# Eight own-token projection blocks moved ahead of the first norm in a hybrid attention layer

### What is the reference?

```python
h = rmsnorm(h_res, norm1_g[l])          # x * rsqrt(mean(x*x) + eps) * g
proj = h @ w_in[l]                      # D_MODEL = 1024 rows
(fq, fk, fv, f_logit, gq, gk, gv, b_logit, a_logit, gz, gate_logit) = jnp.split(proj, IN_SPLIT, axis=-1)
...
y_a = fox_attention(fq, fk, fv, log_f).reshape(B_, L, FOX_W) @ w_branch_a[l]
...
o_b = gated_delta_rule(gq, gk, gv, beta, g)
o_b = rmsnorm(o_b, gdn_norm_g[l]) * jax.nn.silu(gz)
gates = jax.nn.sigmoid(gate_logit).reshape(B_, L, N_BRANCH, D)
mixed = gates[:, :, 0] * y_a + gates[:, :, 1] * y_b
h_res = h_res + mixed @ w_out[l]
# second norm, causal depthwise-conv gated MLP
```

### Which lines change?

- Eight own blocks (`fq` 0 to 3 and `gq` 0 to 3) are computed ahead of `first`. They need only x times the norm's gain, which GpSimd now multiplies; the norm's factor of each token is applied by VectorE as a group of four blocks leaves PSUM (`own_take`), for all own blocks. ScalarE keeps the tanh of z and the gates, from SBUF.
- The weights of own blocks 0 to 3 are now loaded ahead of those of kv block 0, own 4 ahead of kv 1, own 5 to 7 behind it.
- The sums of the norm (`n1_sum`) come behind own 0 and 1 on TensorE; `first` behind own 7.
- From kv block 1 to 15 one own block is placed per kv block; from 16 on as before.
- Own products stream 96 columns in place of 66 or 70; the surplus is overwritten or not read.
- TensorE begins with 36 products of ones.
- The parameters are loaded by the queue of x, ahead of it; ScalarE no longer waits for them before the squares.

```diff
@@ -91,8 +94,10 @@
 
-    steps = [("split", 0), ("split", 1), ("first", 0), ("stat_in", 0)]
     own = [("own", i) for i in range(len(OWN_UNITS))]
+    steps = [("warm", 0)] + own[0:2] + [("n1_sum", 0)] + own[2:4] + [("split", 0), own[4], ("split", 1)] + own[5:EARLY_OWN]
+    steps += [("first", 0), ("own_take", 0), ("own_take", 1), ("stat_in", 0)]
+    own = own[EARLY_OWN:]
     side = []
@@ -137,7 +142,7 @@
                     steps.append(("split", u + 1))
-            if u and (q == 1 or (q == 3 and u % 2)):
+            if u and (q == 1 or (q == 3 and u >= len(KV) - 8 and u % 2)):
                 own_step()
@@ -247,7 +252,8 @@
         ring = sb(ctx, "ring", [P, RING, UNIT])
-        h_own = sb(ctx, "h_own", [P, KD, Q_IN])
+        h_own_flat = sb(ctx, "h_own", [P, KD * Q_IN + WIDE - OWN])
+        r_own = sb(ctx, "r_own", [P, 2, Q_IN])
         gate = [sb(ctx, f"gate{s}", [P, KD, OWN]) for s in range(2)]
...
@@ -493,6 +500,7 @@
         def _(sp):
+            sp.dma_start(prm[:], params).then_inc(sem("params_loaded"), 16)
             for i in range(X_PARTS):
@@ -546,15 +554,19 @@
         def _(pool):
-            pool.dma_start(prm[:], params).then_inc(sem("params_loaded"), 16)
-            pool.wait_ge(sem(f"x_loaded{X_PARTS - 1}"), 16)
+            for i in range(X_PARTS):
+                pool.wait_ge(sem(f"x_loaded{i}"), 16)
+            pool.wait_ge(sem("params_loaded"), 16)
+            gains = prm[:, PARAM["norm1"]:PARAM["norm1"] + KD].unsqueeze(2).broadcast_to([P, KD, Q_IN])
+            nc.gpsimd.tensor_tensor(h_own[:], x_in[:, :, QI0:], gains, ALU.mult).then_inc(sem("pool_start"), 1)
             pool.dma_start(cst[:], consts).then_inc(sem("const_loaded"), 16)
             pool.dma_start(sel_raw[:], selects).then_inc(sem("selects_loaded"), 16)
-            nc.gpsimd.memset(v_tok[64:TP, :, :], 0.0).then_inc(sem("v_tok_zeroed"), 1)
-            pool.wait_ge(sem("v_tok_zeroed"), 1)
+            pool.wait_ge(sem("pool_start"), 1)
+            nc.gpsimd.memset(v_tok[64:TP, :, :], 0.0).then_inc(sem("pool_start"), 1)
+            pool.wait_ge(sem("pool_start"), 2)
             for rows in (n_hl, g_hl, b_hl):
-                nc.gpsimd.memset(rows[2 * R_GRP:P, :].bitcast(F32), 0.0).then_inc(sem("rows_zeroed"), 1)
-            pool.wait_ge(sem("rows_zeroed"), 3)
+                nc.gpsimd.memset(rows[2 * R_GRP:P, :].bitcast(F32), 0.0).then_inc(sem("pool_start"), 1)
+            pool.wait_ge(sem("pool_start"), 5)
             def solve_after(j):
@@ -626,7 +638,13 @@
 
-            def first(_):
+            def warm(_):
+
+                pe.wait_ge(sem("ones"), 1)
+                for _ in range(WARM_PRODUCTS):
+                    nc.tensor.matmul(ps[:, 7, 0:P], ones[:], ones[:], start=True, stop=True)
+
+            def n1_sum(_):
 
@@ -634,6 +652,8 @@
 
+            def first(_):
+                pe.wait_ge(sem("n1_rooted"), 2)
                 pe.wait_ge(sem("small_lo"), 1)
@@ -656,10 +676,11 @@
 
-            def own_products(out, unit, x, tiles, at=0):
-                for k in range(tiles):
-                    mm = nc.tensor.matmul(out, unit_tile(unit, at + k), x[:, k, :], start=(k == 0),
-                                          stop=(k == tiles - 1))
+            def own_products(out, unit, first):
+                for k in range(KD):
+                    at = k * Q_IN + first
+                    mm = nc.tensor.matmul(out, unit_tile(unit, k), h_own_flat[:, at:at + WIDE], start=(k == 0),
+                                          stop=(k == KD - 1))
                 return mm
@@ -667,10 +688,13 @@
                 wait_loaded(pe, ("own", i))
+                if i == 0:
+                    pe.wait_ge(sem("ones"), 1)
+                if i == 0:
+                    pe.wait_ge(sem("pool_start"), 1)
                 wide = OWN_UNITS[i][0] == "gq"
                 w = Q_IN if wide else OWN
-                own_products(ps[:, 4 + group % 2, j * w:(j + 1) * w], ("own", i), h_own[:, :, Q_IN - w:], KD
-                             ).then_inc(UNIT_USED, 1)
+                own_products(ps[:, 4 + group % 2, j * w:j * w + WIDE], ("own", i), Q_IN - w).then_inc(UNIT_USED, 1)
 
...
@@ -1054,7 +1078,6 @@
             def first(_):
-                act.wait_ge(sem("params_loaded"), 16)
                 for k in range(KD):
@@ -1063,6 +1086,7 @@
                 nc.scalar.copy(small_hi[:], small_raw[:]).then_inc(sem("small_hi"), 1)
+                act.wait_ge(sem("params_loaded"), 16)
                 for half in range(2):
@@ -1071,7 +1095,6 @@
                     act.wait_ge(sem("n1_h"), k + 1)
-                    nc.scalar.copy(h_own[:, k, :], h32[:, k % 2, QI0:])
                     nc.scalar.copy(h_hi[:, k, HALO:], h32[:, k % 2, :]).then_inc(sem("n1_hi"), 1)
@@ -1166,18 +1189,15 @@
                 what, j = OWN_UNITS[group * BANK_BLOCKS]
-                act.wait_ge(UNIT_USED, (group + 1) * BANK_BLOCKS)
+                if group not in TANH_GROUPS:
+                    return
                 blocks = slice(j, j + BANK_BLOCKS)
-                w = Q_IN if what == "gq" else OWN
-                src = ps[:, 4 + group % 2, 0:BANK_BLOCKS * w]
-                if what in ("fq", "gq"):
-                    mm = nc.scalar.copy(flat((fq if what == "fq" else q_in)[:, blocks, :]), src)
-                elif what == "z":
-                    nc.scalar.activation(flat(o_raw[:, blocks, :]), src, ACT.Copy, scale=0.5)
-                    mm = nc.scalar.activation(flat(z[:, blocks, :]), src, ACT.Tanh, scale=0.5)
+                act.wait_ge(sem("own_taken"), group + 1)
+                if what == "z":
+                    dst, src = z[:, blocks, :], o_raw[:, blocks, :]
                 else:
-                    mm = nc.scalar.activation(flat(gate[what == "gb"][:, blocks, :]), src, ACT.Tanh, scale=0.5)
-                mm.then_inc(sem("own_taken"), 1)
+                    dst = src = gate[what == "gb"][:, blocks, :]
+                nc.scalar.activation(dst, src, ACT.Tanh).then_inc(sem("own_tanh"), 1)
 
...
@@ -1389,6 +1410,9 @@
                 dve.wait_ge(sem("n1_inverted"), 2)
+                for i, factor in enumerate((1.0, 0.5)):
+                    nc.vector.tensor_scalar(r_own[:, i, :], root1[:, QI0:], factor, None, ALU.mult
+                                            ).then_inc(sem("n1_inverted"), 1)
                 for k in range(KD + 1):
@@ -1526,6 +1550,19 @@
 
+            def own_take(group):
+
+                what, j = OWN_UNITS[group * BANK_BLOCKS]
+                dve.wait_ge(UNIT_USED, (group + 1) * BANK_BLOCKS)
+                if group == 0:
+                    dve.wait_ge(sem("n1_inverted"), 4)
+                blocks = slice(j, j + BANK_BLOCKS)
+                w = Q_IN if what == "gq" else OWN
+                dst = {"fq": fq, "gq": q_in, "z": o_raw, "ga": gate[0], "gb": gate[1]}[what][:, blocks, :]
+                factor = r_own[:, group in TANH_GROUPS, Q_IN - w:].unsqueeze(1).broadcast_to([P, BANK_BLOCKS, w])
+                src = ps[:, 4 + group % 2, 0:BANK_BLOCKS * w].rearrange("p (j t) -> p j t", t=w)
+                nc.vector.tensor_tensor(dst, src, factor, ALU.mult).then_inc(sem("own_taken"), 1)
+
             def q_conv(_):
...
```

More of the change, by code:

```diff
@@ L45 @@
 WIDE = 96
+WARM_PRODUCTS = 36
 OWN_PAD = WIDE - OWN
@@ L77 @@
 OWN_GROUPS = len(OWN_UNITS) // BANK_BLOCKS
+TANH_GROUPS = [g for g in range(OWN_GROUPS) if OWN_UNITS[g * BANK_BLOCKS][0] in ("z", "ga", "gb")]
+EARLY_OWN = 2 * BANK_BLOCKS
 A_UNITS = KD * FOX_BLOCKS // KD
@@ L349, in blocks_of @@
             return buf[:, 0:n * w].rearrange("p (j t) -> p j t", t=w)
+        h_own = blocks_of(h_own_flat, KD, Q_IN)
         own_sq, fox_o = blocks_of(own_sq_flat, HEADS), blocks_of(fox_o_flat, FOX_BLOCKS)
@@ L706, in spread @@
             def spread(select, rows):
-                pe.wait_ge(sem("rows_zeroed"), 3)
+                pe.wait_ge(sem("pool_start"), 5)
                 for half in range(2):
@@ L769, in aqk @@
                 mm.then_inc(SIDE_READY, 1)
-            do = dict(first=first, kv=kv, own=own, k_sum=k_sum, tok=tok_turn, q_norm=q_norm, fq_norm=fq_norm,
+            do = dict(warm=warm, n1_sum=n1_sum, first=first, kv=kv, own=own, k_sum=k_sum, tok=tok_turn, q_norm=q_norm, fq_norm=fq_norm,
                       k_norm=k_norm, fk_sum=fk_sum, fk_norm=fk_norm, head_g=head_g, head_b=head_b, mats=mats,
@@ L1365, in _ @@
             nc.vector.memset(own_sq_flat[:, HEADS * OWN:], 0.0)
+            nc.vector.memset(h_own_flat[:, KD * Q_IN:], 0.0)
             nc.vector.memset(fox_o_flat[:, FOX_BLOCKS * OWN:], 0.0)
@@ L1595, in turn_v @@
                 dve.wait_ge(SIDE_READY, SIDE_NO[("turn_v", b)] + 1)
-                dve.wait_ge(sem("v_tok_zeroed"), 1)
+                dve.wait_ge(sem("pool_start"), 2)
                 nc.vector.tensor_copy(chunks(v_tok[0:T, :, b * P:(b + 1) * P]),
@@ L1618, in fox_in @@
                     nc.vector.tensor_copy(fq_head[rows, side::2, :], fq[rows, :, :]).then_inc(sem("fq_head"), 1)
```

(4 more changed lines are left out.)

### Where does the old version spend its time?

The page is one execution under the profiler, slowest core; times in us unless marked ns, Lnnn a source line. Parts: engine busy times, 40 slices in busy tenths (PEclk is TensorE's granted clock), DMA queues, the critical chain, the costliest instruction groups (busy, mean ns, idle before and its releaser), DMA issues.

```text
span 572.5 us, 9614 instructions; the slowest of 8 cores (568.3 to 572.5 us)
## 1 busy us (share of the span) xinstructions
PE 505.6 (88%) x3900; PEld 447.2 (78%) x3900; DVE 372.4 (65%) x650; ACT 223.7 (39%) x365; POOL 197.4 (34%) x141
## 2 busy tenths in 40 slices
PE   0399999999999999999579898999989988878986
PEld 0299999999999999989558788999989644444543
DVE  3853884473176545679966442798414499999995
ACT  4555425242542442530113421111230677656651
POOL 1742312213113122248860020000031486556674
PEclk9999999999999999999777855899898999888989
DMA  8905333633333534344000643000697999866300
GB/s 232 310 2 165 128 118 107 203 115 124 121 122 104 172 99 129 104 109 148 11 19 22 191 132 131 18 2 1 199 330 266 334 330 317 297 241 230 138 1 18
DMA packets 32160, 83.59 MB, mean 146 GB/s; under 512 B 12067, under 2 KB 12067, under 8 KB 32117
## 3 DMA queue, kind: packets, MB, share of 16 engines
q1 hardware_dynamic: 26072, 80.55, 42.5%
q10 hardware_dynamic: 5693, 1.15, 1.1%
q0 software_dynamic: 352, 1.28, 0.7%
HBM read 81.62 MB, written 1.36 MB: 145 GB/s over the span
## 4 chain that ended last, share of the span: by engine, by line
PE 57%; DVE 32%; issue 4%; DMA 3%; ACT 3%; ACTq 0%; SPq 0%; DVEq 0%; POOLq 0%
PE ps L609 19%; PE ps L661 8%; DVE mlp_lo L490 7%; PE ps L962 7%; DVE ff_conv L1810 4%; DVE ff_u_lo L1830 3%; DVE tanh_out L457 3%; DVE conv_out L461 2%; PE ps L893 2%; PE ps L917 2%; PE ps L866 2%; PE ps L875 2%; PE ps L619 2%; PE ps L928 2%; DVE ff_conv L1807 2%
## 5 line engine op out<-in xcount | busy, mean ns | idle before, releaser
L564 POOL TENSOR_TENSOR w_lo<-ring,w_hi 128x1024 fp32r<-128x1024 f32 x24 | 58.1, 2422 | 149.0 <-ACT w_hi L1054 148.9
L609 PE MATMUL ps<-h_hi,w_hi 128*128 128x268 f32 (+1 forms) x384 | 83.7, 300 | 1.4 <-POOL w_lo L564 1.4
L609 PE MATMUL ps<-h_lo,w_hi 128*128 128x268 f32 (+1 forms) x384 | 79.8, 290 | 0.0
L609 PE MATMUL ps<-h_hi,w_lo 128*128 128x268 f32 (+1 forms) x384 | 79.8, 290 | 0.0
L661 PE MATMUL ps<-h_own,ring 128*128 128x66 f32 (+1 forms) x576 | 68.1, 272 | 0.0
L661 PEld LDWEIGHTS ps<-h_own,ring 128*128 128x128 f32 x576 | 67.5, 192 | 0.0
L609 PEld LDWEIGHTS ps<-h_hi,w_hi 128*128 128x128 f32 x384 | 61.7, 193 | 2.3 <-POOL w_lo L564 1.5
L609 PEld LDWEIGHTS ps<-h_lo,w_hi 128*128 128x128 f32 x384 | 61.2, 192 | 0.0
L609 PEld LDWEIGHTS ps<-h_hi,w_lo 128*128 128x128 f32 x384 | 61.2, 193 | 0.0
L490 POOL TENSOR_TENSOR mlp_lo<-ring,mlp_hi 128x1024 fp32r<-128x1024 f32 x10 | 25.3, 2535 | 101.2 <-ACT mlp_hi L1321 101.2
L1497 DVE SCALAR_TENSOR_TENSOR conv_out<-ps,prm,conv_out 128x528 f32<-128x528 f32 x48 | 36.6, 763 | 19.0 <-ACT conv_out L1114 18.0
(11 more groups left out here) (279 smaller groups left out, 1068.2 us busy)
## 6 DMA issues: line engine op xcount, KB each, us to landing
ring<-in_w_units SPq DMA_DIRECT2D x86, 512.0 KB, 5.0
late<-in_w_units SPq DMA_DIRECT2D x8, 2048.0 KB, 10.3
m_mem<-in_w_units SPq DMA_DIRECT2D x4, 2048.0 KB, 9.5
v_mem<-in_w_units SPq DMA_DIRECT2D x4, 1536.0 KB, 9.7
x_in<-in_x_t SPq DMA_DIRECT2D x4, 528.0 KB, 7.9
x_t_blocks<-tri_solved SPq DMA_DIRECT2D x6, 96.0 KB, 3.9
sel_raw<-in_selects POOLq DMA_DIRECT2D x1, 512.0 KB, 10.2
small_raw<-in_w_small SPq DMA_DIRECT2D x1, 384.0 KB, 11.0
```

What stands on the lines that cost most here:

```text
L564: nc.gpsimd.tensor_tensor(w_lo[:, u % 2, :], ring[:, slot, :], w_hi[:, u % 2, :].bitcast(F32), ALU.subtract).then_inc(sem("w_lo"), 1)
L609: mm = nc.tensor.matmul(out[:, half, :], a(s, k), x[:, k, HALO - halo + half * HL:HALO + (half + 1) * HL], start=start and n == 0, stop=st ...
```

### How fast was the old version?

| what | value |
|---|---|
| time, median of 3 runs | 574.31 us (572.41 to 576.31) |
| profiled execution, its own time | 574.51 us |
| its span (slowest core; all cores 568.3 to 572.5) | 572.5 us |
| busy: TensorE / weight load / VectorE / ScalarE / GpSimd | 88% / 78% / 65% / 39% / 34% |
| chain that ended last: TensorE / VectorE | 57% / 32% |

### What was expected?

TensorE was taken to set the pace from 25.65 us. 13.8 - 8.3 + 2.3 - 2.2 - 1 = 4.6 us gained, likelier 5.3 since 2.2 is an upper bound: 574.3 - 5.3 = 569.0 us, range 563.5 to 574.

### What happened to the run time?

The kernel now needs 1.1% more time.

The changed kernel takes 580.05 us (median of 9 runs, 578.12 to 583.64) against 574.94 us for the kernel before, measured beside it. The ratio is 1.0108, 95% interval [1.0073, 1.0144]: 1.1% slower, some 6 us, where 5.3 us faster was forecast. Two of the nine runs of the kernel before (592.82 and 615.37 us) and two of the twelve runs without early blocks further down were in a slower state of the chip; all ratios leave such runs out.

The account below looks back on a forecast made before the run.

Parts of the forecast that it names:

- new waits of VectorE: VectorE takes over nine evictions and its query convolution falls into busier kv blocks: an estimated 1 us lost.
- the start: First kv products wait behind ten weight units and own 7: they start near 34 us, not 25.65; 8.3 us lost.
- the slow start: First 120 kv products took 146 ns each, against 127 ns for later ones; products running ahead should regain 2.3 us.
- the columns: Own products streaming 96 columns start every 113 ns, 66-column ones every 108 ns: 28 blocks lose at most 2.2 us.
- The norm's sums: At the start they wait behind two own blocks, moving the norm's chain back about 5 us, hidden under the loads.
- The gain: Eight own blocks of 1.73 us leave TensorE's busy stretch, 13.8 us; net of all terms 4.6, likelier 5.3 us faster.
- The rival way to a slower kernel: Weights so late that kv products start at 43 us, time near 578 us; slower by over 1% had chance 0.08.

### Why was the prediction wrong?

**The main cause.** The change made the kernel 6 us slower because the query convolution on VectorE is tied to the last of the own blocks that it reads. It moved with them from kv block 8 to kv block 4, where it runs right ahead of the third of five gate steps (work of VectorE for the gates of attention and recurrence). The convolution takes 5.2 us, the gate step 8.5 us, and VectorE is busy with such work from 77.5 to 92.2 us. The taps of kv block 4, the operations that read this block out of its pair of PSUM banks, come too late by it; kv block 6 needs the pair, and TensorE waits 5.5 us, on each of the eight cores. With only the gate steps moved two kv blocks back the kernel took 569.95 us in place of 580.05 us, ratio to the kernel before 0.9919 [0.9889, 0.9948]; with only the convolution put back at kv block 8 it took 573.31 us, 0.9967 [0.9946, 0.9989]. Either edit takes the whole wait away.

**The step that failed** is a term of the sum: the prediction put 1 us on new waits of VectorE, with the remark that the convolution falls into busier kv blocks. It measured 8.2 us: 5.5 us of wait, and 2.7 us because the next 24 products took 5.70 us in place of 3.03 us, at a granted clock of 0.50. A small product of TensorE in kv block 6, the fifth key sum, confirms it: it starts at 102.0 us in the changed kernel and at 93.8 us with only the convolution put back, with the kv products starting 0.1 us apart (medians of the cores). The only figure that the prediction gives beside the term is an average, a third of VectorE free between 60 and 120 us. That average hides that the work comes in pieces, here of 5.2 us and of 6.4 us, the gate step in the kernel before. One such piece between two groups of taps left TensorE without a wait, the gate step in the kernel before and the convolution in the kernel with moved gate steps; the two in a row did not. By the order of the trace some 3.4 us of the wait come from this row, and 2.1 us from one addition in the gate step that ran six times as long beside a GpSimd operation, which the prediction did not consider either.

**The part that only comes after.** With the start, the slow start, the columns and this term as measured, the sum 13.8 - 9.1 + 2.7 - 0.8 - 8.2 is a loss of 1.6 us. In the profiled executions (medians of the cores) the changed kernel is 2.9 us behind the kernel before at kv block 16 and 5.1 us at the end. The rest arises between the first row maximum of attention and the first residual of the recurrence: the two medians lie 75.2 us apart in the changed kernel, 70.7 us in the kernel before, 71.6 us in the one with moved gate steps. From 300 to 320 us the granted clock is 0.99 or 1.00 on seven of the eight cores of the kernel before, 0.66 to 0.92 on the cores of the changed kernel and 0.91 to 1.00 with moved gate steps; these are the same times and not the same work. What decides where the low clock falls there was not tested; it stays open.

**The start came out right, in part by luck.** The prediction had the first kv product near 34 us, since ten weight loads come ahead of it; it came at 34.8 us (25.65 us before). It let 8.8 MB arrive at 237 to 280 GB/s by 32 to 34 us; at these two rates alone 8.8 MB take 31 to 37 us. Measured were some 330 GB/s from 11 to 23 us, and a load that the forecast did not single out: own blocks 0 and 1 run at half clock (32 records in 6.82 us) to 22.74 us, own block 5 needs the buffer of own block 1, and its load, 6.40 us, ends at 29.16 us. Three own blocks then take TensorE to 34.8 us. The norm's sums came 7.1 us later (22.56 us in place of 15.51 us), where about 5 were forecast; this stayed hidden, as forecast, since TensorE goes over to the kv products without a gap.

**The slow start was removed, but not by the products of ones.** The first 120 products took 14.87 us in place of 17.57 us on the slowest cores, 2.7 us where 2.3 us were forecast (15.0 and 17.2 us by the medians of the cores). The products of ones end at 11.4 us; TensorE is idle for 4.5 us, and the first own blocks run at a granted clock of 0.56 from 16 to 23 us. It is 1.00 from 23 us on, while own blocks still run. In the kernel that keeps the products of ones and leaves out the early blocks, the first 120 products took 17.1 us (median of the cores), hardly less than before the change.

**The columns cost little.** A block of 96 columns takes 1.76 us in place of 1.73 us: 0.8 us for the 28 blocks behind the start, where at most 2.2 us had been allowed.

**The gain was there.** Eight blocks left the stretch that TensorE sets. With the gate steps moved out of the way the time is 0.8% below the kernel before, 4.7 us (0.0081 of 574.94 us), near the forecast gain of 5.3 us; but the kernel before has the gate steps elsewhere, and moving them there alone was not run. With convolution and gate steps both where the kernel before has them, the time is 1.9 us below it. Leaving the early blocks out of that kernel gave 576.8 us, 1.0038 [1.001, 1.0066]: the early blocks are worth 3 to 4 us, and the other parts cost some 2 us and do not explain the loss. The rival way to a slower kernel that the prediction named, weights so late that the products start at 43 us, did not occur.

### What carries over to other kernels?

When work is moved earlier, list what is triggered by its end: a consumer tied to the last of the moved blocks moves with them, onto an engine that may be full there. A mean busy share does not price that; look at the longest run of consecutive work of that engine between two of its deadlines, here the taps that free a pair of PSUM banks, and add up the pieces that program order puts in a row. And a wait of TensorE can cost more than its length: here 5.5 us of wait were followed by 5.8 us at half clock, and cost 8.2 us.

### What did the runs show of the hardware?

A short VectorE operation took six times its time beside GpSimd. The addition at L1477 (32x528, SBUF to SBUF) took 2.56 us in the changed kernel and 0.42 us in the kernel with moved gate steps. In the changed kernel a GpSimd operation began 0.13 us ahead of it and ended at 88.41 us, 0.28 us before it ended:

```profile
86.00 2.41 POOL L576 TENSOR_TENSOR w_lo<-ring,w_hi 128x1024 fp32r<-128x1024 f32 x1 [8.46 <-ACT w_hi L1078]
```

The Trainium skill, page "SBUF — State Buffer", section "SBUF: two separate sides", says that VectorE and GpSimd share a pair of ports under an exclusive lock, that a VectorE operation needs the pair when it runs in a mode with two ports, and that the one that comes second is blocked for the whole instruction of the first. By that rule the addition, if it runs in such a mode, would end just behind the GpSimd operation, and the trace agrees; no trace here names the mode. VectorE works without a gap from the addition to the taps, so 2.1 us (2.56 less 0.42) of the wait of TensorE come from there, by the order of the trace; no run tests it alone.

After 5.5 us without a product TensorE's granted clock was 0.50 for the next 5.8 us, and 0.99 from 100.5 to 120 us, while products ran on; after 4.5 us without one, at 11.4 to 15.9 us, it was 0.56 from 16 to 23 us and 1.00 from 23 to 30 us. The Trainium skill, page "TensorE: Matmul & The Clock Gate", section "What's actually happening", says that the engine's default is the low level and that activity releases the high one; both places agree with it.
